# Projections and rotary embedding of the next head, issued inside the attention loop of the current one

## The chip, the cores and the metric

One Trainium2 chip, all 8 cores. Each core runs the same program on its own half of one latent request and on two context requests; no core waits for another. The time is device microseconds of the slowest core, from runs of the whole layer. Engines are called as in the profile: PE (TensorE), ACT (ScalarE), DVE (VectorE), POOL (GpSimd), SP (SyncE).

## The reference, cut to what matters

One layer over latent tokens (4 requests of 4096) and context tokens (16 of 256), model width 1024. Input projection, then two groups side by side: differential attention with 8 heads, and a bidirectional gated linear recurrence (RG-LRU); both are gated with SiLU, concatenated and projected out. The part that the change touches is the attention:

```
h = rms_norm(x, g_pre) * (1 + scale) + shift
q, k, v, g_att, x_lru, g_lru = split(h @ w_in)
q, k = axial_rope(q), axial_rope(k)          # latent tokens only
k_all, v_all = concat(cache_k, k), concat(cache_v, v)
s = einsum('bqhmd,bkhmd->bhmqk', q, k_all) / sqrt(64)   # two maps m per head
p = softmax(s);  a = p[:, :, 0] - lam * p[:, :, 1]
o = einsum('bhqk,bkhe->bqhe', a, v_all)
att = rms_norm(o, g_subln) * (1 - lam_init) * silu(g_att)
```

Context tokens attend to their own request only, without rotary embedding; their keys and values are outputs too.

## The kernel before

A core owns 2048 latent queries, all 4096 latent keys of that request, 512 cached keys, and 512 context tokens (two requests of 256). It runs in four parts: modulation and normalised input, transposed into `hT` (bf16, model width on the partitions, lines 312 to 399); eight heads of attention in order (lines 501 to 607); eight blocks of the recurrence; the output projection. Between parts stands a fence over all engines.

Every engine runs its instructions in the order in which the Python program adds them (`P.add`); semaphore waits are worked out from reads and writes of named tiles and PSUM banks (`Prog.add`, line 51). So the order of the text is the order of each queue: an instruction that waits holds up everything behind it on its engine. DMAs are issued by SP or by POOL and stand in those queues.

One head has five stages, one after the other:

1. POOL loads the weights of head h+1 (`load_head_w`, `wA`, two buffers), this head's cached keys (`ckb`, in its bf16 form) and cached values. PE transposes the cached keys into bank 7, DVE copies them to `kT`.
2. Rope (lines 524 to 536): 12 groups of 512 tokens, 8 for K and 4 for Q. Eight matmuls of 512 columns make one group in a PSUM bank; ACT copies it to bf16 (`qb`), DVE multiplies it by the cosine (`rt1`); PE multiplies `qb` with a permutation matrix (`pmat`) into a second bank, DVE multiplies that by the signed sine (`rt2`), POOL adds both into `kT` or `qT`. The permutation of one group is issued after the projections of the next (`rope_finish`), and groups alternate between two pairs of banks. The cosine and sine tables (2 MB each) lie in SBUF from the start on (`cosT`, `sinT`).
3. V (lines 538 to 557): for the core's own 16 token tiles V and the gate together, 256 columns a matmul, for the other 16 tiles V alone, 128 columns. Banks 0 to 3 take turns. ACT and DVE copy V to `vh` and work out the gate (tanh, then a product) in `gatt`.
4. Prompt (lines 559 to 577): Q, K, and K, V and gate by token tile for the context tokens.
5. Attention (`attention_jobs`, line 436): four jobs of 512 latent queries with 36 key tiles, then two context jobs of 256 queries with 2 key tiles: 148 key tiles in one list. For each key tile PE makes the scores of both maps (`issue_S`, 64 rows each, two banks of 0 to 3), ACT the exponential of both in one instruction of 1024 columns, and PE 8 matmuls of 129 columns with V (`issue_AV`), into banks 4 to 6. Scores are issued two key tiles ahead. At the end of a job (`finish`, line 475) DVE copies banks 4 to 6 away, and normalises and subtracts the two maps.

Then follows the norm of the head (lines 591 to 607): DVE squares and sums, ACT takes a square root, DVE scales, PE transposes five groups into bank 7, DVE copies them and SP writes them to `mix_d`.

Names: `mm` matmul, `tr` transpose, `dve`, `act`, `pool` one instruction of that engine, `bank(i)` PSUM bank i.

Of the kernel before, what the change touches and what calls it, by code (L numbers as in the profile page):

```python
# [187 lines left out]
def build_program():  # L188
# [311 lines left out]

    for h in range(8):
        w = wA[h % 2]
        wk = ("wA", h % 2)
        if h + 1 < 8:
            load_head_w(h + 1)
        dma("gpsimd", ckb, ck_v[:, :, h * 128:(h + 1) * 128], [], ["ckb"], "ckb")
        dma("gpsimd", vh[:, 0:4, 0:128], cv_v[:, :, h * 128:(h + 1) * 128], [], [("vh", "c")], ("vh", "c"))
        for t in range(4):
            tr(bank_bf(7)[:, t * 128:(t + 1) * 128], ckb[:, t, :], ["ckb"], [("ps", 7)])
        dve("tensor_copy", [("ps", 7)], [("kT", "c")], kT[:, 0:512], bank_bf(7)[:, 0:512])  # L510
        note('h%d rope' % h)
        def rope_finish(gi):
            isq = gi >= 8
            g = gi - 8 if isq else gi
            pb = (gi % 2) * 2
            s_ = gi % 2
            mm(bank(pb + 1), pmat, qb[s_], True, True, [("qb", s_), "pmat"], [("ps", pb + 1)])
            dve("tensor_tensor", [("ps", pb + 1), "sinT"], [("rt2", s_)], rt2[s_], bank(pb + 1), sinT[:, g * 512:(g + 1) * 512], ALU.mult)
            if isq:
                pool("tensor_tensor", [("rt1", s_), ("rt2", s_)], [("qT", g)], qT[:, g * 512:(g + 1) * 512], rt1[s_], rt2[s_], ALU.add)  # L520
            else:
                pool("tensor_tensor", [("rt1", s_), ("rt2", s_)], [("kT", g)], kT[:, 512 + g * 512:512 + (g + 1) * 512], rt1[s_], rt2[s_], ALU.add)

        for gi in range(12):
            isq = gi >= 8
            g = gi - 8 if isq else gi
            c0 = 0 if isq else 128
            pb = (gi % 2) * 2
            s_ = gi % 2
            for kc in range(8):  # L530
                mm(bank(pb), w[:, kc, c0:c0 + 128], hT[:, kc, g * 512:(g + 1) * 512], kc == 0, kc == 7, [wk, ("hT", g)], [("ps", pb)])
            if gi >= 1:
                rope_finish(gi - 1)
            act(qb[s_], bank(pb), AF.Copy, [("ps", pb)], [("qb", s_)])
            dve("tensor_tensor", [("ps", pb), "cosT"], [("rt1", s_)], rt1[s_], bank(pb), cosT[:, g * 512:(g + 1) * 512], ALU.mult)
        rope_finish(11)
        note('h%d v' % h)
        for i0 in range(0, 16, 2):
            pb = (i0 // 2) % PBMOD
            for ii in range(2):  # L540
                i = i0 + ii
                for kc in range(8):
                    mm(bank(pb)[:, ii * 256:(ii + 1) * 256], hT[:, kc, i * 128:(i + 1) * 128], w[:, kc, 256:512], kc == 0 and ii == 0, kc == 7,
                       [wk, ("hT", i // 4)], [("ps", pb)], skip=True)
            pv = bank(pb).rearrange("p (a b) -> p a b", a=2)
            dve("tensor_copy", [("ps", pb)], [("vh", (4 + i0) // 4), "vhx"], vh[:, 4 + i0:6 + i0, 0:128], pv[:, :, 0:128])
            act(gatt[:, i0:i0 + 2, :], pv[:, :, 128:256], AF.Tanh if EXPT != 'B' else AF.Identity, [("ps", pb)] + (["vhx"] if EXPT == 'A' else []), [("gatt", i0 // 4)], scale=0.5)
            dve("scalar_tensor_tensor", [("gatt", i0 // 4), ("ps", pb)], [("gatt", i0 // 4)], gatt[:, i0:i0 + 2, :], gatt[:, i0:i0 + 2, :], 1.0,
                pv[:, :, 128:256], ALU.add, ALU.mult)
        for i0 in range(16, 32, 4):  # L550
            pb = (i0 // 4) % 4
            for ii in range(4):
                i = i0 + ii
                for kc in range(8):
                    mm(bank(pb)[:, ii * 128:(ii + 1) * 128], hT[:, kc, i * 128:(i + 1) * 128], w[:, kc, 256:384], kc == 0 and ii == 0, kc == 7,
                       [wk, ("hT", i // 4)], [("ps", pb)], skip=True)
            act(vh[:, 4 + i0:8 + i0, 0:128], bank(pb).rearrange("p (a b) -> p a b", a=4), AF.Copy, [("ps", pb)], [("vh", (4 + i0) // 4)])
        note('h%d prompt' % h)
        for kc in range(8):
            mm(bank(0), w[:, kc, 0:128], hT[:, kc, T_S:T_S + T_P], kc == 0, kc == 7, [wk, ("hT", 8)], [("ps", 0)])  # L560
        for kc in range(8):
            mm(bank(1), w[:, kc, 128:256], hT[:, kc, T_S:T_S + T_P], kc == 0, kc == 7, [wk, ("hT", 8)], [("ps", 1)])
        act(qTp, bank(0), AF.Copy, [("ps", 0)], ["qTp"])
        dve("tensor_copy", [("ps", 1)], ["kTp"], kTp, bank(1))
        for i in range(4):
            pb = 2 + i % 2
            for kc in range(8):
                mm(bank(pb)[:, 0:384], hT[:, kc, T_S + i * 128:T_S + (i + 1) * 128], w[:, kc, 128:512], kc == 0, kc == 7,
                   [wk, ("hT", 8)], [("ps", pb)])
            dve("tensor_copy", [("ps", pb)], ["nk_st"], nk_st[:, i, :], bank(pb)[:, 0:128])  # L570
            dve("tensor_copy", [("ps", pb)], ["nv_st"], nv_st[:, i, :], bank(pb)[:, 128:256])
            act(vp[:, i, 0:128], bank(pb)[:, 128:256], AF.Copy, [("ps", pb)], [("vp", i // 2)])
            act(gatt[:, 16 + i, :], bank(pb)[:, 256:384], AF.Tanh, [("ps", pb)], [("gatt", 4)], scale=0.5)
            dve("scalar_tensor_tensor", [("gatt", 4), ("ps", pb)], [("gatt", 4)], gatt[:, 16 + i, :], gatt[:, 16 + i, :], 1.0,
                bank(pb)[:, 256:384], ALU.add, ALU.mult)
# [392 lines left out]
```

How the kernel before makes its waits and increments, by code:

```python
                def run(eng):  # L131
                    waited = {}
                    for op in per_eng[ename]:
                        for d in op.deps:
                            k = ("dma", d.dma_key) if d.is_dma else ("eng", d.eng)
                            if waited.get(k, 0) >= d.ordinal:
                                continue
                            waited[k] = d.ordinal
                            eng.wait_ge(sems[k], d.ordinal)
                        ins = op.fn(eng)
                        if op.signal:
                            k = ("dma", op.dma_key) if op.is_dma else ("eng", op.eng)
                            ins.then_inc(sems[k], 16 if op.is_dma else 1)
                    for k, v in cnt.items():
                        if k[0] == "dma" and dma_owner.get(k[1]) == ename and waited.get(k, 0) < v:
                            eng.wait_ge(sems[k], v)
```

## Time and profile before

| | us |
|---|---|
| median of 3 runs | 3059.72 (3059.52 to 3062.37) |
| profiled execution | 3062.08 |
| its span, slowest core (core 4) | 3060.6 |
| spans of the 8 cores | 3049.5 to 3060.6 |
| PE busy | 2228.4 |
| ACT busy | 1744.9 |
| DVE busy | 1086.7 |
| POOL busy | 458.8 |

The profile shows one execution on its slowest core. PE is the matmul unit; its weight loads stand apart as PEld and overlap with it. Matmuls are pipelined, so a matmul's own duration is longer than its distance to the next one: read distances, or busy time over a count. PEclk is the granted share of TensorE's clock, 1.00 for 2.4 GHz and 0.50 for 1.2 GHz. In a timeline, a row is a run of like instructions: start, length, engine, source line, operation, output and input, count; in brackets the idle time before it and what ended it. Nearly all instructions are recorded under the lines of the helpers (L243 `mm`, L247 `tr`, L251 `act`, L257 `dve` and `pool`, L267 and L269 `dma`), so stages are told apart by time and shape.

### The profile page before, as it was taken

The numbers are of one execution on the slowest core, as the hardware profiler recorded it, in microseconds if no ns is written. First come the engines' busy times: TensorE is split into PE (matmuls) and PEld (weight loads), VectorE is DVE, ScalarE is ACT, GpSimd is POOL, SyncE is SP. The second block draws the span as 40 slices with busy tenths as digits, with TensorE's granted clock in tenths as the row PEclk, the third lists the DMA queues.
The fourth block names the chain that finished last, engine by engine and source line by source line (L and its number), as shares of the span: only waits on it lengthen the run. The fifth ranks groups of instructions, "written<-read, shape, count | busy, mean of one in ns | idle before, by whom it ended". The sixth has DMA issues, their size and how long they took to land.

```text
span 3060.6 us, 50636 instructions; the slowest of 8 cores (3049.5 to 3060.6 us)
## 1 busy us (share of the span) xinstructions
PE 2228.4 (73%) x17988; PEld 1306.9 (43%) x18064; DVE 1086.7 (36%) x2018; ACT 1744.9 (57%) x2315; POOL 458.8 (15%) x390
## 2 busy tenths in 40 slices
PE   5357996995995995995995995993566555556198
PEld 5345553563663663663663663662222222112043
DVE  0333115115115115115115115114566666676211
ACT  0541891891891792792792792692565556656111
POOL 1002101101101101101101101100122222222133
PEclk9998997997997997997997997996777776677599
DMA  5631100100100100100100000002000000000576
GB/s 169 218 110 34 24 3 9 24 4 9 24 3 9 24 3 10 24 3 10 24 3 10 10 3 10 8 1 37 0 16 16 16 16 10 6 16 9 105 196 189
DMA packets 94820, 108.42 MB, mean 35 GB/s; under 512 B 53616, under 2 KB 76400, under 8 KB 94064
## 3 DMA queue, kind: packets, MB, share of 16 engines
q0 software_dynamic: 35584, 51.42, 7.8%
q1 hardware_dynamic: 58992, 53.78, 6.0%
q8 instruction: 150, 2.46, 0.3%
q14 instruction: 94, 0.77, 0.1%
HBM read 98.91 MB, written 26.23 MB: 41 GB/s over the span
## 4 chain that ended last, share of the span: by engine, by line
PE 62%; DVE 12%; ACT 10%; issue 9%; DMA 5%; POOL 1%; DVEq 1%; ACTq 0%; SPq 0%; POOLq 0%
PE psum L243 61%; DVE arena L257 12%; ACT arena L251 8%; ACT arena L253 1%; DMA arena<-w_ada 1%; ACT L251 1%; DMA arena<-w_out 1%; DMA arena<-mix_d 1%; PE psum L247 1%; DVEq L139 1%; POOL arena L257 1%; DMA arena<-w_lru 0%; DMA arena<-ck 0%; ACTq L139 0%; DMA mix_d<-arena 0%
## 5 line engine op out<-in xcount | busy, mean ns | idle before, releaser
L243 PE MATMUL psum<-arena 128*128 128x129 bf16 (+7 forms) x17508 | 2163.9, 282 | 507.9 <-DVE arena L257 277.7
L243 PEld LDWEIGHTS psum<-arena 128*128 128x128 bf16 (+2 forms) x17584 | 1262.7, 102 | 1409.0 <-issue 940.1
L251 ACT ACTIVATE arena<-psum 128x1024 bf16<-128x1024 f32 (+5 forms) x1568 | 1266.4, 948 | 630.0 <-PE psum L243 508.6
L257 POOL TENSOR_TENSOR arena<-arena 128x512 bf16<-128x512 f32 (+5 forms) x276 | 384.9, 1398 | 1157.3 <-DVE arena L257 758.6
L257 DVE COPY arena<-psum 128x128 f32<-128x128 f32 (+4 forms) x240 | 99.1, 424 | 1027.0 <-PE psum L243 958.6
L257 DVE SCALAR_TENSOR_TENSOR arena<-arena 128x128 bf16<-128x128 f32 (+6 forms) x473 | 253.3, 544 | 189.7 <-ACT arena L251 110.9
L247 PE MATMUL psum<-arena 128*128 128x128 bf16 x480 | 64.5, 304 | 311.8 <-DVE arena L257 293.0
L251 ACT ACT_TABLE_LOAD x67 | 86.0, 1283 | 321.1 <-DVE arena L257 174.8
L251 ACT ACTIVATE arena<-arena 128x512 f32<-128x512 f32 (+5 forms) x276 | 169.0, 632 | 103.9 <-DVE arena L257 85.4
L251 ACT ACTIVATE arena<-psum,arena 128x512 f32<-128x512 f32 (+2 forms) x292 | 176.4, 639 | 78.2 <-DVE arena L257 41.5
L257 DVE TENSOR_TENSOR arena<-psum,arena 128x512 f32<-128x512 f32 (+2 forms) x201 | 127.5, 673 | 190.6 <-PE psum L243 160.8
L247 PEld LDWEIGHTS psum<-arena 128*128 128x128 bf16 x480 | 44.5, 133 | 331.7 <-issue 331.7
L257 DVE TENSOR_TENSOR_SCAN arena<-arena 128x1024 f32<-128x1024 f32 (+2 forms) x72 | 132.5, 1867 | 5.3 <-DVE arena L257 0.9
L257 DVE TENSOR_SCALAR arena<-arena 128x128 f32<-128x128 f32 (+6 forms) x323 | 106.3, 330 | 40.0 <-DVE arena L257 6.8
L253 ACT ACTIVATE arena<-psum 128x1024 bf16<-128x1024 f32 x20 | 20.5, 1024 | 171.3 <-PE psum L243 171.3
L257 DVE SCALAR_TENSOR_TENSOR arena<-arena,psum 128x256 f32<-128x256 f32 (+2 forms) x136 | 62.9, 468 | 143.4 <-ACT arena L251 143.4
L267 POOL DMA_DIRECT2D arena<-cv x8 | 6.0, 749 | 697.0 <-PE psum L243 697.0
L257 DVE TENSOR_TENSOR arena<-arena 128x1024 f32<-128x1024 f32 (+3 forms) x131 | 100.8, 790 | 27.2 <-ACT arena L251 22.1
L257 DVE RECIPROCAL arena<-arena 128x1 f32<-128x1 f32 (+3 forms) x112 | 20.8, 186 | 209.7 <-ACT arena L251 204.8
L257 DVE TENSOR_SCALAR arena<-psum,arena 128x512 f32<-128x512 f32 (+2 forms) x116 | 74.4, 641 | 26.5 <-ACT arena L251 17.2
L257 DVE CAST arena<-psum 128x256 bf16<-128x256 f32 (+1 forms) x72 | 32.5, 452 | 87.9 <-PE psum L243 87.3
L269 POOL DMA_DIRECT2D arena<-w_ada x12 | 10.7, 894 | 210.6 <-PE psum L243 204.6
(26 smaller groups left out, 197.5 us busy)
## 6 DMA issues: line engine op xcount, KB each, us to landing
arena<-xs SPq DMA_DIRECT2D x48, 512.0 KB, 4.6
arena<-w_ada POOLq DMA_DIRECT2D x12, 1024.0 KB, 6.2
arena<-mix_d SPq DMA_DIRECT2D x20, 512.0 KB, 6.7
arena<-w_att POOLq DMA_DIRECT2D x8, 1024.0 KB, 10.4
y_s<-arena POOLq DMA_DIRECT2D x16, 512.0 KB, 5.4
mix_d<-arena SPq DMA_DIRECT2D x48, 128.0 KB, 1.7
arena<-xp SPq DMA_DIRECT2D x8, 512.0 KB, 4.2
arena<-w_lru POOLq DMA_DIRECT2D x8, 512.0 KB, 8.0
```

Source lines behind the costliest of these rows:

```text
L139: eng.wait_ge(sems[k], d.ordinal)
L243: P.add("tensor", lambda e: e.matmul(out, lhsT=lhsT, rhs=rhs, start=start, stop=stop, skip_group_check=skip), reads, writes)
L247: P.add("tensor", lambda e: e.transpose(out=out, in_=in_, identity=ident), list(reads) + ["ident"], writes)
L251: P.add("scalar", lambda e: e.activation(out=out, in_=in_, func=func, scale=scale, bias=bias), reads, writes)
L253: P.add("scalar", lambda e: e.activation(out=out, in_=in_, func=func, scale=scale, bias=bias, accum_out=accum), reads, writes)
L257: P.add(eng, lambda e: getattr(e, name)(*args, **kw), reads, writes)
L267: P.add(eng, lambda e: e.dma_start(out=out, in_=in_, max_dma_last_dim=4096), reads, writes, dma_key=key)
L269: P.add(eng, lambda e: e.dma_start(out=out, in_=in_), reads, writes, dma_key=key)
```

## The change

Buffers `kT`, `qT` and `vh` become two each; the resident tables `cosT` and `sinT` go, and per group two slices of 512 columns are loaded by SP (`ct`, `sn`, two buffers each).

Stages 1 to 3 for latent tokens become a generator `gen_proj(h)` that uses bank 7 alone: cached keys and values, 12 rope groups (projection, then the bf16 copy, now on DVE, and the cosine product, then permutation and sine product in the same bank, then the sum on POOL), and V for all 32 token tiles in 8 groups of 4, without the gate. A `yield` stands after every second matmul of a rope group, after every sixth of V, and twice after each step of DVE. Stage 4 and the gate of the core's own 16 tiles (128 columns a matmul) become `tail_proj(h)`.

Before the heads, `gen_proj(0)` runs through. For each head: `tail_proj(h)`, then the load of the weights of head h+2, then attention, in which after each key tile from the third on (`idx >= 2`) the generator of head h+1 is advanced by one step; what is left of it is run after the last key tile. The last head has no generator. `finish` and the norm are as before.

```
-    cosT = ar.alloc([T_S], F32)
-    sinT = ar.alloc([T_S], F32)
-    dma("gpsimd", cosT, rope_cos, [], ["cosT"], "cosT")
-    dma("gpsimd", sinT, rope_ssin, [], ["sinT"], "sinT")
...
+    kT = [ar.alloc([512 + T_S], BF16) for _ in range(2)]
+    qT = [ar.alloc([T_OWN], BF16) for _ in range(2)]
+    vh = [ar.alloc([36, 130], BF16) for _ in range(2)]
...
+    def gen_proj(h):
+        st_ = h % 2
+        w = wA[st_]
...
+        dma("gpsimd", ckb, ck_v[:, :, h * 128:(h + 1) * 128], [], ["ckb"], "ckb")
+        dma("gpsimd", vh_[:, 0:4, 0:128], cv_v[:, :, h * 128:(h + 1) * 128], [], [("vh", st_, "c")], ("vhc", st_))
+        for t in range(4):
+            tr(bank_bf(7)[:, t * 128:(t + 1) * 128], ckb[:, t, :], ["ckb"], [("ps", 7)])
+        dve("tensor_copy", [("ps", 7)], [("kT", st_, "c")], kT_[:, 0:512], bank_bf(7)[:, 0:512])
+        yield
+        yield
+        for gi in range(12):
+            isq = gi >= 8
+            g = gi - 8 if isq else gi
+            c0 = 0 if isq else 128
+            s_ = gi % 2
+            dma("sync", ct[s_], rope_cos[:, g * 512:(g + 1) * 512], [], [("ct", s_)], ("ct", s_))
+            dma("sync", sn[s_], rope_ssin[:, g * 512:(g + 1) * 512], [], [("sn", s_)], ("sn", s_))
+            for kc in range(8):
+                mm(bank(7), w[:, kc, c0:c0 + 128], hT[:, kc, g * 512:(g + 1) * 512], kc == 0, kc == 7, [wk, ("hT", g)], [("ps", 7)])
+                if kc % 2 == 1:
+                    yield
+            dve("tensor_copy", [("ps", 7)], [("qb", s_)], qb[s_], bank(7))
+            dve("tensor_tensor", [("ps", 7), ("ct", s_)], [("rt1", s_)], rt1[s_], bank(7), ct[s_], ALU.mult)
+            yield
+            yield
+            mm(bank(7), pmat, qb[s_], True, True, [("qb", s_), "pmat"], [("ps", 7)])
+            dve("tensor_tensor", [("ps", 7), ("sn", s_)], [("rt2", s_)], rt2[s_], bank(7), sn[s_], ALU.mult)
+            if isq:
+                pool("tensor_tensor", [("rt1", s_), ("rt2", s_)], [("qT", st_, g)], qT_[:, g * 512:(g + 1) * 512], rt1[s_], rt2[s_], ALU.add)
+            else:
+                pool("tensor_tensor", [("rt1", s_), ("rt2", s_)], [("kT", st_, g)], kT_[:, 512 + g * 512:512 + (g + 1) * 512], rt1[s_], rt2[s_], ALU.add)
+            yield
+            yield
+        cnt_ = 0
+        for f in range(8):
+            for ii in range(4):
+                i = f * 4 + ii
+                for kc in range(8):
+                    mm(bank(7)[:, ii * 128:(ii + 1) * 128], hT[:, kc, i * 128:(i + 1) * 128], w[:, kc, 256:384], kc == 0 and ii == 0, kc == 7,
+                       [wk, ("hT", i // 4)], [("ps", 7)], skip=True)
+                    cnt_ += 1
+                    if cnt_ % 6 == 0:
+                        yield
+            dve("tensor_copy", [("ps", 7)], [("vh", st_, 1 + f)], vh_[:, 4 + f * 4:8 + f * 4, 0:128], bank(7).rearrange("p (a b) -> p a b", a=4))
+            yield
+            yield
+
+    def tail_proj(h):
...
+        act(qTp, bank(0), AF.Copy, [("ps", 0)], ["qTp"])
+        dve("tensor_copy", [("ps", 1)], ["kTp"], kTp, bank(1))
+        for i in range(4):
+            pb = 2 + i % 2
...
+            dve("tensor_copy", [("ps", pb)], ["nk_st"], nk_st[:, i, :], bank(pb)[:, 0:128])
+            dve("tensor_copy", [("ps", pb)], ["nv_st"], nv_st[:, i, :], bank(pb)[:, 128:256])
+            dve("tensor_copy", [("ps", pb)], [("vp", i // 2)], vp[:, i, 0:128], bank(pb)[:, 128:256])
+            act(gatt[:, 16 + i, :], bank(pb)[:, 256:384], AF.Tanh, [("ps", pb)], [("gatt", 4)], scale=0.5)
...
+        for f in range(4):
+            pb = f % 2
+            for ii in range(4):
+                i = f * 4 + ii
+                for kc in range(8):
+                    mm(bank(pb)[:, ii * 128:(ii + 1) * 128], hT[:, kc, i * 128:(i + 1) * 128], w[:, kc, 384:512], kc == 0 and ii == 0, kc == 7,
+                       [wk, ("hT", i // 4)], [("ps", pb)], skip=True)
+            gsl = gatt[:, f * 4:f * 4 + 4, :].rearrange("p a b -> p (a b)")
+            act(gsl, bank(pb), AF.Tanh, [("ps", pb)], [("gatt", f)], scale=0.5)
+            dve("scalar_tensor_tensor", [("gatt", f), ("ps", pb)], [("gatt", f)], gsl, gsl, 1.0, bank(pb), ALU.add, ALU.mult)
+
+    def attention_jobs(jobs, filler):
...
             issue_AV(idx)
-
+            if filler is not None and idx >= 2:
+                next(filler, None)
+        if filler is not None:
+            for _ in filler:
+                pass
+
+    load_head_w(1)
+    for _ in gen_proj(0):
+        pass
     for h in range(8):
...
+        tail_proj(h)
+        if h + 2 < 8:
+            load_head_w(h + 2)
...
-        attention_jobs(jobs)
+        attention_jobs(jobs, gen_proj(h + 1) if h + 1 < 8 else None)
```

## Rows read from the trace of the kernel before

**Rows 1.** The page: busy us, share, instructions; granted clock in 40 slices.

```profile
PE 2228.4 (73%) x17988; PEld 1306.9 (43%) x18064; DVE 1086.7 (36%) x2018; ACT 1744.9 (57%) x2315; POOL 458.8 (15%) x390
...
PEclk9998997997997997997997997996777776677599
```

**Rows 2.** Head 1 by stage: length, busy PE, PEld, DVE, ACT, POOL; PEclk, DMA.

```profile
492.09:518.13 26.04, 25.26 (x105) 10.92 (x107) 14.66 (x24) 7.17 (x12) 12.68 (x10) 0.92 0.01 4
518.13:539.41 21.28, 21.28 (x257) 19.76 (x257) 7.51 (x18) 6.15 (x12) 2.50 (x2) 1.00 0.01 2
539.41:548.84 9.43, 8.83 (x48) 4.36 (x48) 2.72 (x10) 2.53 (x8) 0.00 (x0) 1.00 0.00 0
548.84:690.90 142.06, 135.07 (x1457) 84.02 (x1456) 17.98 (x53) 135.49 (x150) 9.56 (x6) 1.00 0.09 15
690.90:724.47 33.57, 4.62 (x32) 3.00 (x34) 22.23 (x57) 1.50 (x2) 0.00 (x0) 0.50 0.05 17
```

**Rows 3.** Timeline, ACT, the second job of attention of head 0.

```profile
354.05 33.10 ACT L251 ACTIVATE arena<-psum 128x1024 bf16<-128x1024 f32 x36 [0.82 <-PE psum L243]
```

**Rows 4.** Timeline, all engines, end of the first job of head 0.

```profile
350.94 0.69 PEld L243 LDWEIGHTS psum<-arena 128*128 128x128 bf16 x10 [0.23 <-issue]
351.40 1.76 DVE L257 COPY arena<-psum 128x387 f32<-128x387 f32 x3 [35.06 <-PE psum L243]
...
353.82 0.66 PEld L243 LDWEIGHTS psum<-arena 128*128 128x128 bf16 x10 [0.23 <-issue]
...
354.70 0.66 PEld L243 LDWEIGHTS psum<-arena 128*128 128x128 bf16 x10 [0.23 <-issue]
...
356.86 0.35 DVE L257 SCALAR_TENSOR_TENSOR arena<-arena 128x128 f32<-128x128 f32 x1
```

**Rows 5.** Groups by shape, PE, 498 to 539.3: count, busy us, mean ns, idle.

```profile
L243 PE MATMUL psum<-arena 128*128 128x512 bf16 x89 | 19.9, 379 | 0.8 <-ACT arena L251 0.7
...
L243 PE MATMUL psum<-arena 128*128 128x128 bf16 x128 | 7.3, 219 | 0.0
```

**Rows 6.** Timeline, last transposes of head 1 and cached keys of head 2.

```profile
722.16 0.59 PE L247 MATMUL psum<-arena 128*128 128x128 bf16 x4 [0.81 <-DVE arena L257]
...
724.47 1.06 PE L243 MATMUL psum<-arena 128*128 128x512 bf16 x2 [0.22 <-issue]
```

**Rows 7.** Groups by shape, DVE, 253 to 339.

```profile
L257 DVE TENSOR_TENSOR arena<-psum,arena 128x512 f32<-128x512 f32 x24 | 15.5, 685 | 10.9 <-PE psum L243 7.0 <-ACT arena L251 3.8 <-DVE arena L257 0.2
...
L257 DVE CAST arena<-psum 128x512 bf16<-128x512 f32 x1 | 0.7, 692 | 9.1 <-PE psum L243 9.1
```

**Rows 8.** Timeline, the context jobs at the end of head 1.

```profile
693.19 1.11 PE L243 MATMUL psum<-arena 128*128 128x129 bf16 x8 [4.60 <-DVE arena L257]
...
698.78 0.35 DVE L257 SCALAR_TENSOR_TENSOR arena<-arena 128x128 f32<-128x128 f32 x1
```

**Rows 9.** DMA issues: queue, count, KB each, median us to landing.

```profile
arena<-w_att POOLq DMA_DIRECT2D x8, 1024.0 KB, 10.4
...
nk<-arena POOLq DMA_DIRECT2D x8, 256.0 KB, 2.8
...
arena<-ck POOLq DMA_DIRECT2D x8, 128.0 KB, 10.2
```

**Rows 10.** Timeline, start of head 0.

```profile
246.11 0.77 POOL L267 DMA_DIRECT2D arena<-ck  x1
...
257.03 0.59 PE L247 MATMUL psum<-arena 128*128 128x128 bf16 x4 [18.72 <-DMA arena<-ck]
```

**Rows 11.** Three stretches: the start of head 1, two in the recurrence.

```profile
492.09:496.30 4.21, 4.21 (x10) 1.47 (x10) 0.53 (x2) 0.60 (x1) 0.00 (x0) 0.50 0.06 20
2190.00:2200.00 10.00, 6.15 (x16) 1.92 (x16) 6.57 (x8) 9.25 (x15) 5.06 (x6) 0.50 0.00 1
2176.00:2182.00 6.00, 2.17 (x10) 0.78 (x8) 4.51 (x4) 3.11 (x3) 0.42 (x1) 1.00 0.00 0
```

**Rows 12.** Timeline, ACT, V stage of head 1.

```profile
520.76 1.28 ACT L251 ACT_TABLE_LOAD   x1 [2.99 <-POOL arena L257]
```

More of the change, by code:

```diff
@@ L401, in build_program @@
     ar.off = cbase
-    kT = ar.alloc([512 + T_S], BF16)
-    qT = ar.alloc([T_OWN], BF16)
-    vh = ar.alloc([36, 130], BF16)
+    kT = [ar.alloc([512 + T_S], BF16) for _ in range(2)]
+    qT = [ar.alloc([T_OWN], BF16) for _ in range(2)]
+    vh = [ar.alloc([36, 130], BF16) for _ in range(2)]
     ckb = ar.alloc([4, 128], BF16)
@@ L413, in build_program @@
     rt1 = [ar.alloc([512], F32) for _ in range(2)]
+    rt2 = [ar.alloc([512], F32) for _ in range(2)]
     qb = [ar.alloc([512], BF16) for _ in range(2)]
-    rt2 = [ar.alloc([512], F32) for _ in range(2)]
+    ct = [ar.alloc([512], F32) for _ in range(2)]
+    sn = [ar.alloc([512], F32) for _ in range(2)]
     o_all = ar.alloc([20, 128], F32)
@@ L423, in build_program @@
     mixo = [ar.alloc([512], BF16) for _ in range(2)]
-    pool("memset", [], ["vh1"], vh[:, :, 128:130], 1.0)
+    for st_ in range(2):
+        pool("memset", [], [("vh1", st_)], vh[st_][:, :, 128:130], 1.0)
     pool("memset", [], ["vp1"], vp[:, :, 128:130], 1.0)
@@ L431, in build_program @@
     nv_v = nv.rearrange("(t p) f -> p t f", p=128)
-    ecount = [0]
-    scount = [0]
-    def attention_jobs(jobs):
+    def gen_proj(h):
+        st_ = h % 2
+        w = wA[st_]
+        wk = ("wA", st_)
+        kT_, qT_, vh_ = kT[st_], qT[st_], vh[st_]
+        dma("gpsimd", ckb, ck_v[:, :, h * 128:(h + 1) * 128], [], ["ckb"], "ckb")
[41 more added lines that the diff above has]
+            yield
@@ L499, in attention_jobs @@
             issue_AV(idx)
-    for h in range(8):
[L502 to L575, printed above, removed]
-        dma("gpsimd", nk_v[:, :, h * 128:(h + 1) * 128], nk_st, ["nk_st"], [], "nk_out")
-        dma("gpsimd", nv_v[:, :, h * 128:(h + 1) * 128], nv_st, ["nv_st"], [], "nv_out")
@@ L578, in build_program @@
+            if filler is not None and idx >= 2:
[6 more added lines that the diff above has]
+        pass
+    for h in range(8):
+        st_ = h % 2
+        tail_proj(h)
+        if h + 2 < 8:
+            load_head_w(h + 2)
         note('h%d attn' % h)
-        kt_list = [(kT[:, t * 128:(t + 1) * 128], ("kT", "c")) for t in range(4)] + \
-                  [(kT[:, 512 + i * 128:512 + (i + 1) * 128], ("kT", i // 4)) for i in range(32)]
@@ L581, in build_program @@
-        v_list = [(vh[:, t, 0:129], ("vh", "c")) for t in range(4)] + [(vh[:, 4 + i, 0:129], ("vh", (4 + i) // 4)) for i in range(32)]
+        kT_, qT_, vh_ = kT[st_], qT[st_], vh[st_]
+        kt_list = [(kT_[:, t * 128:(t + 1) * 128], ("kT", st_, "c")) for t in range(4)] + \
+                  [(kT_[:, 512 + i * 128:512 + (i + 1) * 128], ("kT", st_, i // 4)) for i in range(32)]
+        v_list = [(vh_[:, t, 0:129], ("vh", st_, "c")) for t in range(4)] + [(vh_[:, 4 + i, 0:129], ("vh", st_, 1 + i // 4)) for i in range(32)]
@@ L582, in build_program @@
         jobs = []
         for qg in range(4):
-            jobs.append((kt_list, v_list, qT[:, qg * 512:(qg + 1) * 512], 512, qg * 4, [("qT", qg), "vh1"]))
+            jobs.append((kt_list, v_list, qT_[:, qg * 512:(qg + 1) * 512], 512, qg * 4, [("qT", st_, qg), ("vh1", st_)]))
         for s in range(2):
```

13 lines of the change are left out of this document (added).

## The prediction

> **What bounds the kernel now.** I read the page first [rows 1]: PE is busy 73% of the span, no engine is near 100%, and the clock line shows no stage of the heads that is slow throughout. The average says little, so I cut one head (h=1, 492.09 to 724.47, 232.4 us; the eight start at 257.8 and then every 231.5 to 233) into its stages [rows 2]. Rope projections (26.0), V with the gate columns (21.3) and the prompt part (9.4) are PE: 25.3 of 26.0, 21.3 of 21.3, 8.8 of 9.4. In attention (142.1) PE shows 135.1 and ACT 135.5: two engines close to full, and the question of this case is which has room. The last 33.6 (norm, transposes) belong to DVE.
>
> In attention ACT makes 36 exponentials in 33.10 us, 0.919 each, without a gap [rows 3]. PE, just after a job's end, when ACT is the late one, goes from one key tile to the next in 0.88 (weight loads at 353.82 and 354.70) [rows 4]. So ACT ends the step, but PE is only 0.04 behind it: the busy 135.1 is nearly real. At a job's end PE waits for three DVE copies: the weight loads from 350.94 to 353.82 are two steps in 2.88, so this step is 2.0 instead of 0.88. PE needs 35 x 0.88 + 2.0 = 32.8 per job, and a job takes 33.10 + 0.82 = 33.9 [rows 3]: 1.1 of room per job, four jobs, 4.4 per head. That is all that attention has to offer.
>
> A rule speaks for more room. The Trainium skill ("Perfetto Trace Analysis", Identifying the Most-Contended Engine) says that matmul busy time is a poor measure of headroom and that the busy share of weight loads should be taken. Here that is 84.0 of 142.1, 59% [rows 2], which would leave 58 us per head, more than all that is moved in. The 0.88 contradicts it [rows 4]; what it would give is the first rival.
>
> **The change, part by part**, per head, from PE's time unless said otherwise.
>
> (a) Moved into attention: 12 groups of 8 projections and one rotation, 108 matmuls of 512 columns, at 19.9/89 = 0.224 [rows 5]: 24.2. V: 256 matmuls of 128 columns at 7.3/128 = 0.057 [rows 5]; of the 146 filler calls (key tiles 2 to 147) 98 go to the cache transposes and the rope groups (2 + 12 x 8), so 48 remain; V groups 0 to 5 (192 matmuls, 10.9) go in before the last long job ends. Four transposes, 0.6 [rows 6]. Sum 35.7.
>
> (b) Room used: -4.4. The steps with a filler matmul then take 0.88 + 0.45, the empty ones are PE's as well, since ACT has caught up. Net 31.3.
>
> (c) DVE at a job's end. The rotation matmul waits for a cast and a cosine product on DVE (0.69 + 0.69 [rows 7]), and both write or read bank 7. In most groups PE comes to it three steps after the last projection, 2.6 us against 0.05 + 1.4 + 0.25: no wait. But a job's end puts 351.40 to 357.21 = 5.8 us of DVE work in the queue [rows 4]. Of the ends at key tiles 35, 71, 107 and 143 only that at 71 falls in a group's last projections (filler call 70 = 2 + 8 x 8 + 4): the cast is then queued behind it, ready some 7.5 us after the last AV, while PE is there after 2.4 + 2 x 0.88. Stall 3.5 (0 to 5).
>
> (d) The rest of the generator. V group 6 fits into the 4.6 that PE idles before the last prompt job [rows 8]: free. Its copy stands in DVE behind that job's work (to 699.1), then group 7 (32 matmuls), then its copy, and only then the norm's DVE work. Clock: the stretch 690.90 to 724.47 is at 0.50, 1.2 GHz [rows 2], after PE's idling, so group 7 takes 32 x twice 0.057 = 3.6: 0.7 + 0.2 + 3.6 + 0.2 + 0.7 = 5.4 (at 2.4 GHz 3.8). I take 5.4.
>
> (e) The cached keys. Filler call 1 issues their load on POOL and PE's transposes follow at once. POOL's queue holds, ahead of it, the weight load for head h+2, which cannot start before the last gate matmul has read the same buffer. In before the same pair stands in the same order: the 128 KB of cached keys take 10.2 to land, the weights 10.4, while a 256 KB store from POOL takes 2.8 [rows 9]; at the first head PE got them 10.9 after the load's issue at 246.11 [rows 10]. So they are there about 0.25 + 0.87 + 10.9 = 12 after the last gate matmul. PE reaches the transposes after 1.8 (tanh and product of gate group 3, which hold bank 1) and, from there, scores 0.4, an exponential of 1.1 and three steps of 0.92 [rows 3], 4.3: 6.1. Stall 5.9, plus about 1 for the clock after such a gap: 7 (4.5 to 9.5), in heads 0 to 5; head 6 has no weight load and no stall. Queued behind PE there: everything, ACT first, which has two tiles left.
>
> (f) Removed outside, heads 1 to 7: 26.0 + 21.3 = 47.3, and the transposes of cached keys with their wait for a copy (722.16 + 0.59 to 724.47 [rows 6]): 1.7. Added back: the gates alone, 128 matmuls of 128 columns: 7.3. The prompt part is now first after the gap: the clock needs 4.2 at 1.2 GHz [rows 11] as rope did, so 16 matmuls take 5.5 instead of 3.4; its four token tiles took 6.1. The first tanh after the norm's square root needs a table load, 1.28 on ACT [rows 12], hidden under V before; now it stands between DVE's copies and the release of a bank with only two banks: with one more DVE copy, 7.4 instead of 6.1. The first scores wait for gate group 3: +1.1. From 724.47 to the first scores: -1.7 + 5.5 + 7.4 + 7.3 + 1.1 = 19.6, before 56.75 (548.84): -37.2 (-34 to -39). If ACT's moved copies (0.6 each) cost DVE nothing, it is since DVE has 18.0 of 142 to do in attention.
>
> (g) Head 0 has no attention to hide in, and one bank instead of four. A group goes: 8 matmuls, cast, product, rotation, product, in one chain. At 1.2 GHz 3.6 + 0.05 + 1.45 + 0.25 + 0.55 + 0.69 + 0.3 = 6.9, at 2.4 GHz 5.0; times 12: 83 or 60. V: 8 x (1.8 + 1.2) = 24, cold 37. Which clock, the nearest rows tell only in part: at 2176 to 2182 PE worked 2.2 of 6 us at 2.4 GHz, and from 2190 to 2200 6.2 of 10 at 1.2 GHz, in bursts with waits between them as here [rows 11]. I take rope at 1.2 and V at 2.4 GHz: 107. With prompt and gates (18.2) and 1.1: 126.3 against 56.7 before: +69.6 (+46 to +83).
>
> (h) Cosine and sine are loaded per group by SP, 2 x 256 KB, two groups ahead (16 steps), against 2.8 for 256 KB [rows 9]: nothing, and even twice that is covered. The two 2 MB loads leave the start, where they stood before the last of the modulation weights: -1 (0 to -3). Everything after the heads is unchanged.
>
> Sum: 7 x (31.3 + 3.5 + 5.4) = 281.4; 6 x 7 = 42; 7 x -37.2 = -260.4; +69.6; -1. Together +131.6. The profiled execution is 3062.08 (span 3060.6, 1.5 around it) and 2.4 above the median 3059.72, so 3062.1 + 131.6 - 2.4 = 3191. The moved matmuls almost balance what leaves (219 against 260); the waits that come with them, and head 0, make the loss.
>
> **Rivals.** 1. PE has room in attention: the step's 0.88 would hold time that filler matmuls can use. Then the net 31.3 of (a) and (b) is zero: 3191 - 219 = 2972, a gain. It decides from 131.6 / 7 = 18.8 hidden of the 31.3: a key tile with 0.45 of filler would then take 1.1 instead of 1.33. For it: weight loads busy 59%. Against: 0.88 with ACT late, row after row. 5%.
> 2. The waits don't come: the keys land early, DVE slips the cast in, head 0 stays warm: -42 - 24.5 - 11 - 23 = 3090; with the low ends of (f) and (g) besides, about 3065. Against: the queues are in order and the code's order fixes them. 12%.
> 3. The clock: gaps of 3 to 7 us come into each head's attention, which has PEclk 1.00 now [rows 2]. If each of the two gaps cost a stretch like the 4.2 at 1.2 GHz and the idle DVE waits at the other job ends added one more each, three more times 2 us more in 7 heads, 42: 3233; should it stay down for half of attention, 70 us x 0.5 x 7 = 245 more. 6%.
>
> **Numbers.** Forecast, slower for the reasons above, 77%. A kernel of this spread can be told from no change at 0.2%, about 6 us. Faster: 5% (rival 1) and 3% of rival 2; same 4%; slower 88%. The range from 3105 to 3250 takes in the low ends (-15 for e, -24 c, -11 d, -23 g: 3118) and the high ones (+15, +10, +13, +21 for f: 3250).
>
> **What would show it.** A head period of about 242 instead of 232 (heads 1 to 5: +31.3 + 3.5 + 5.4 + 7 - 37.2 = +10), head 0 longer by 117, head 7 shorter by 37; from the first scores to the norm 189 instead of 142; in attention ACT idle behind PE rather than back to back; one PE wait for the cached keys of 5 to 7 per head, absent in head 6; head 0's projections 107 instead of 47. Wrong would be: key tile steps that stay at 0.92 with filler in them (rival 1), transposes without a wait, or a head period at or below that of before.

## The result and the profile after

The changed kernel takes 3192.8 us (median of 10 runs) where the kernel before takes 3061.4 (10 runs, taken with them): a ratio of 1.042, 95% interval 1.0395 to 1.0442, so 131 us slower. The forecast was 3191. Some runs of most kernels here were disturbed on one half of the chip: they stand in these two medians, but not in the ratio and in no comparison or range below.

The profiled execution of after spans 3190.1 us, 129.5 more than before. Its page, busy time and granted clock in 40 slices:

```profile
PE 2289.2 (72%) x19088; PEld 1307.4 (41%) x19088; DVE 1169.5 (37%) x2114; ACT 1727.5 (54%) x2123; POOL 456.7 (14%) x389
...
PEclk9995799799799799799899899898777777777599
```

Against [rows 1] the shares hardly move, and the page alone would not tell where the time went. The fourth digit of the clock is 5 and was 8: that is head 0, whose projections now run alone ahead of everything. The stages tell the rest. Columns as in [rows 2]: first head 0's projections, then of head 1 the prompt part with the gates, the stretch from its first scores to its last, and from there to the last copy before the norm:

```profile
255.67:363.06 107.39, 70.33 (x365) 32.72 (x366) 28.61 (x43) 0.00 (x0) 15.15 (x12) 0.57 0.20 59
604.64:624.68 20.04, 18.12 (x180) 12.24 (x178) 6.90 (x21) 4.78 (x9) 1.57 (x2) 0.91 0.30 92
624.68:808.32 183.64, 171.44 (x1764) 100.93 (x1764) 44.21 (x87) 145.17 (x148) 23.17 (x16) 0.95 0.15 37
808.32:823.54 15.22, 7.22 (x70) 6.56 (x70) 8.45 (x26) 0.60 (x1) 0.00 (x0) 0.78 0.01 2
```

In the kernel before, head 1 from first to last scores, and from there to the first scores of head 2:

```profile
548.84:688.26 139.42, 134.75 (x1455) 83.87 (x1455) 16.08 (x46) 134.89 (x149) 9.56 (x6) 1.00 0.09 15
688.26:781.06 92.80, 60.05 (x445) 38.31 (x450) 49.03 (x113) 17.94 (x35) 15.19 (x12) 0.80 0.02 8
```

From first to last scores head 1 takes 183.6, where before took 139.4; from its last scores to the next head's first scores there are 59.3, where before had 92.8. The one grew by 44.2, the other fell by 33.5: a head is 10.7 longer. In medians over the eight cores (core medians, below), the first scores of head 0 start 68.4 later (380.7 instead of 312.3), from there to the last scores of head 7 it is 59.1 more (1826.4 instead of 1767.3), and the rest is 1.2 more: 128.7.

What the 44 consist of can be read by cutting the attention stretch at its two waits:

```profile
624.68:636.10 11.42, 5.13 (x34) 2.76 (x35) 0.69 (x1) 5.50 (x6) 2.40 (x3) 0.82 0.86 115
636.10:642.00 5.90, 5.90 (x37) 3.36 (x38) 0.42 (x1) 2.77 (x3) 0.00 (x0) 0.50 0.02 2
642.00:720.00 78.00, 76.66 (x747) 41.18 (x745) 21.84 (x41) 66.29 (x68) 10.14 (x8) 1.00 0.18 55
720.00:725.30 5.30, 2.06 (x23) 1.28 (x23) 4.18 (x12) 2.05 (x3) 0.00 (x0) 0.90 0.00 0
725.30:732.00 6.70, 6.70 (x39) 3.27 (x40) 0.69 (x1) 3.07 (x3) 1.26 (x1) 0.57 0.28 81
732.00:808.30 76.30, 74.98 (x888) 49.06 (x889) 16.37 (x32) 65.49 (x67) 9.37 (x4) 1.00 0.03 9
```

In the two long pieces PE is busy 98% at 2.4 GHz: full. In the first and the fourth it waits. Behind each wait the granted clock is 0.50 and 0.57, 1.2 GHz for most of 5.9 and 6.7 us, with PE busy all the time; before had 1.00 throughout attention [rows 2]. By half of 5.9 and 43% of 6.7, these stretches cost 2.9 each on top of the waits. The waits are 3.8 and 3.2 us; with the 31.3 that the prediction had for the moved matmuls (e5 below measures that part by itself) this makes 31.3 + 3.8 + 3.2 + 5.8 = 44.1.

The first wait, in the timeline of POOL and then of PE at the start of head 1 (start, length, what, in brackets the idle time and its end):

```profile
625.25 0.90 POOL L267 DMA_DIRECT2D arena<-w_att  x1 [5.29 <-PE psum L243]
626.14 0.78 POOL L267 DMA_DIRECT2D arena<-ck  x1
...
636.10 0.58 PE L247 MATMUL psum<-arena 128*128 128x128 bf16 x4 [3.81 <-DMA arena<-ck]
```

POOL holds the weight load back until the last gate matmul is done, the load of 128 KB of cached keys goes out behind it, and the four transposes get the keys 10.0 after their issue. PE stands 3.8 there, and ACT 4.7 behind PE.

The second, at the end of the second long job of head 1 (timeline of DVE and PE):

```profile
723.59 0.35 DVE L257 SCALAR_TENSOR_TENSOR arena<-arena 128x128 f32<-128x128 f32 x1
723.86 0.68 DVE L257 CAST arena<-psum 128x512 bf16<-128x512 f32 x1
724.46 0.68 DVE L257 TENSOR_TENSOR arena<-psum,arena 128x512 f32<-128x512 f32 x1
...
725.28 2.00 PE L243 MATMUL psum<-arena 128*128 128x512 bf16 x10 [3.21 <-DVE arena L257]
```

The cast and the cosine product of a rope group stand in DVE's queue behind the scaling of the job that has just ended; the rotation matmul waits 3.2 for them, and ACT 3.8 for scores that are queued behind the rotation.

Where nothing waits, the steps are as long as PE's work in them. Weight loads of PE in the third job of head 1 (the rows left out are those of the scores, 64 rows each):

```profile
742.22 0.57 PEld L243 LDWEIGHTS psum<-arena 128*128 128x128 bf16 x10 [0.23 <-issue]
...
743.53 0.66 PEld L243 LDWEIGHTS psum<-arena 128*128 128x128 bf16 x10 [0.23 <-issue]
744.41 0.66 PEld L243 LDWEIGHTS psum<-arena 128*128 128x128 bf16 x10 [0.23 <-issue]
```

A key tile with filler takes 743.53 - 742.22 = 1.31, one without 744.41 - 743.53 = 0.88. ACT, which ran without a gap before [rows 3], now waits for PE ahead of 41 of 67 tiles, mostly where filler has lengthened PE's step (groups by shape, ACT, from 725.3 to 808; behind the last stroke the idle time and what ended it):

```profile
L251 ACT ACTIVATE arena<-psum 128x1024 bf16<-128x1024 f32 x67 | 66.8, 1023 | 15.5 <-PE psum L243 15.2
```

At the end of a head the rest of the generator is drained ahead of the norm (timeline, DVE and PE):

```profile
819.34 0.68 DVE L257 CAST arena<-psum 128x512 bf16<-128x512 f32 x1
...
820.17 3.37 PE L243 MATMUL psum<-arena 128*128 128x128 bf16 x32 [3.95 <-DVE arena L257]
...
824.26 0.68 DVE L257 TENSOR_TENSOR arena<-arena 128x512 f32<-128x512 f32 x1
```

The cast at 819.34 is the copy of V group 6, the 32 matmuls are group 7. The norm's first operation at 824.26 follows that cast by 4.9. And head 0's projections go through one bank, one chain per group (timeline, PE, one of twelve; DVE's operations between them are left out):

```profile
260.78 0.59 PE L243 MATMUL psum<-arena 128*128 128x512 bf16 x1 [1.54 <-DVE arena L257]
...
262.31 3.57 PE L243 MATMUL psum<-arena 128*128 128x512 bf16 x8 [0.94 <-DVE arena L257]
...
267.43 0.59 PE L243 MATMUL psum<-arena 128*128 128x512 bf16 x1 [1.54 <-DVE arena L257]
```

From rotation to rotation 6.65, and eight matmuls in 3.57 are 0.45 each, twice the 0.224 of [rows 5]: 1.2 GHz.

### The profile page after: what moved, and what is told of

Read it like the earlier page. It is cut to its first block, busy times and chain, and to the rows that moved or that the text cites. A ratio compares the mean times of both kernels' runs of the same rounds, so it can differ in the third digit from the quotient of the medians.

```text
span 3190.1 us, 52849 instructions; the slowest of 8 cores (3178.0 to 3190.1 us)
## 1 busy us (share of the span) xinstructions
PE 2289.2 (72%) x19088; PEld 1307.4 (41%) x19088; DVE 1169.5 (37%) x2114; ACT 1727.5 (54%) x2123; POOL 456.7 (14%) x389
## 4 chain that ended last, share of the span: by engine, by line
PE 61%; DVE 13%; issue 9%; ACT 9%; DMA 6%; POOL 1%; DVEq 1%; ACTq 0%; SPq 0%; POOLq 0%
PE psum L243 61%; DVE arena L257 13%; ACT arena L251 6%; DMA arena<-ck 2%; ACT L251 2%; ACT arena L253 1%; DMA arena<-w_out 1%; DMA arena<-mix_d 1%; DMA arena<-w_ada 1%; PE psum L247 1%; DVEq L139 1%; POOL arena L257 0%; POOL arena L267 0%; DMA arena<-w_lru 0%; DMA mix_d<-arena 0%
## 5 line engine op out<-in xcount | busy, mean ns | idle before, releaser
L243 PE MATMUL psum<-arena 128*128 128x129 bf16 (+6 forms) x18608 | 2227.0, 284 | 583.6 <-DVE arena L257 373.6
L251 ACT ACTIVATE arena<-psum 128x1024 bf16<-128x1024 f32 (+3 forms) x1376 | 1249.0, 952 | 748.5 <-PE psum L243 706.6
L257 DVE CAST arena<-psum 128x512 bf16<-128x512 f32 (+1 forms) x200 | 125.1, 626 | 814.9 <-PE psum L243 814.9
L257 DVE TENSOR_TENSOR arena<-psum,arena 128x512 f32<-128x512 f32 (+2 forms) x201 | 135.4, 674 | 239.3 <-PE psum L243 239.3
L257 DVE COPY arena<-psum 128x387 f32<-128x387 f32 (+4 forms) x240 | 99.0, 424 | 309.1 <-PE psum L243 174.9
L269 POOL DMA_DIRECT2D nk<-arena x8 | 6.5, 814 | 726.7 <-DVE arena L257 726.7
L257 DVE SCALAR_TENSOR_TENSOR arena<-arena,psum 128x512 f32<-128x512 f32 (+1 forms) x104 | 58.0, 564 | 134.3 <-ACT arena L251 134.3
L257 DVE TENSOR_SCALAR arena<-psum,arena 128x512 f32<-128x512 f32 (+2 forms) x116 | 74.4, 642 | 26.3 <-ACT arena L251 17.4
```

Of the source, the lines that this page charges most:

```text
L243: P.add("tensor", lambda e: e.matmul(out, lhsT=lhsT, rhs=rhs, start=start, stop=stop, skip_group_check=skip), reads, writes)
L251: P.add("scalar", lambda e: e.activation(out=out, in_=in_, func=func, scale=scale, bias=bias), reads, writes)
L257: P.add(eng, lambda e: getattr(e, name)(*args, **kw), reads, writes)
L269: P.add(eng, lambda e: e.dma_start(out=out, in_=in_), reads, writes, dma_key=key)
```

## The experiments

Six of them take the changed kernel apart (e1 to e6), three ask where the kernel before really has room (e7 to e9). The times of e1 to e6 are set against the 3192.8 of after. "Scores stretch" is from a head's first scores to its last, the gap from there to the next head's first scores. The kernel before, run beside these kernels, took 3062.3 to 3062.8 (e1 to e4), 3062.3 to 3067.7 (e5 to e8) and 3059.8 to 3064.2 (e9), so some 5 us between two kernels' times can come from the runs alone.

**e1: the keys' load ahead of the weights'.** The loads of cached keys and values leave the generator and are issued before the gates and the weight load of the next head but one.

```
+    load_ck(0)     # load_ck: the two loads that gen_proj issued
...
     for h in range(8):
...
+        if h + 1 < 8: load_ck(h + 1)
         tail_proj(h)
         if h + 2 < 8: load_head_w(h + 2)
```

> The load of the next head's cached keys and values stands on POOL ahead of the context part, so ahead of the weight load for head h+2; nothing else differs from the changed kernel (3192.8). Theory (PE is the full engine in attention, and its wait for the keys is on the path): PE's wait at the cached-key transposes, 4.0 to 6.4 us in heads 0 to 5 of the changed kernel's trace, is gone, and with it some of the clock's fall behind it: 25 to 40 us less, 3153 to 3168. Rival (ACT, two key tiles ahead, and the waits behind it absorb the stall): within 8 us of 3193.

Measured: 3160.0 to 3162.0, 31 less, as the theory had it. The profile has no wait of PE for the keys left. In core medians the scores stretches of heads 0 to 5, those with a weight load, lost 43, 7.2 each, where the waits themselves are 27 on the slowest core; the gaps between heads gave back 7 of it and start and rest 2, for which the edit has no reason. The load's place in POOL's queue is the cause, and the clock behind the wait is part of the price.

**e2: head 0 on four banks.** Its projections are issued as in the kernel before, rotating through banks 0 to 3. With the banks come that kernel's order (the rotation behind the next group's projections) and its bf16 copy on ACT; cosine and sine still come in slices.

```
-    for _ in gen_proj(0): pass
+    proj0()      # the loops of the kernel before, without the gate columns
```

> Head 0's projections, which run before any attention, use four banks in turn, the rotation of a group issued after the next group's projections and the bf16 copy on ACT, as in the kernel before; cosine and sine still come in slices. Theory: the one-bank chain of head 0 (107 us in the changed kernel's trace, 255.7 to 363.1) goes back to 26 + 15 to 45 us and the clock stays at 2.4 GHz: 55 to 66 us less, 3127 to 3138. Rival (the slices of cosine and sine, loaded two groups ahead, set the pace of the groups when nothing else does): 25 to 45 us less.

Measured: 3127.6 to 3128.7, 65 less, as the theory had it. The same work as in the first line of stages above, in columns as there:

```profile
262.20:310.38 48.18, 41.31 (x366) 25.20 (x365) 21.29 (x32) 7.17 (x12) 15.21 (x12) 0.94 0.48 132
```

48 instead of 107, at a clock of 0.94 instead of 0.57. The chain through the single bank is the cause: without it PE has work at hand, and the granted clock comes with it. Banks, order and the copy's engine changed together and are not told apart. The rival is right in a small part: DVE waits 11.8 us in all for slices of the sine (seven waits, up to 3.0), and the rope part takes 33.9 (262.20 to 296.14), where four banks with resident tables took 26.0 [rows 2]. In core medians the first scores come 59 earlier (322.0 instead of 380.7); another 7.6 lie in the heads, which the edit does not touch, and there PE's waits for the keys happened to be shorter, 20.9 in six heads instead of 26.3.

**e3: the scaling at a job's end in pieces.** DVE's pairs that scale a finished job are issued one per key tile, from the third on, instead of all at once.

```
             for qs in range(nqs):
-                dve("tensor_scalar", ...)
-                dve("scalar_tensor_tensor", ...)
+                pend.append(pair)      # pair() issues these two
...
             issue_AV(idx)
+            wait_[0] -= 1              # 4 at a job's end
+            if pend and wait_[0] <= 0:
+                pend.pop(0)()
```

> At a job's end DVE still copies the three banks and works out the denominators at once; the four pairs of scaling and subtracting are issued one per key tile from the third tile on. Theory: the rotation matmul at the second job's end no longer waits 3.4 us behind 5.8 us of DVE work, nor does the clock fall behind that wait (6.8 us at 1.2 GHz in the trace): 3.4 to 6 us in each of seven heads, 24 to 42 us less, 3151 to 3169. Rival (the stall only moves to the sine product or the V copy behind the spread pairs): within 8 us of 3193.

Measured: 3163.1 to 3165.7, 29 less, 4.1 per head, as the theory had it. PE's waits for DVE fell by as much, 29, and the rotation's wait is gone in all seven heads. The waits of PE (total us, times, longest) in the changed kernel and then in e3:

```profile
PE psum L243 <- DVE arena L257: 373.6, 170, 18.7
```

```profile
PE psum L243 <- DVE arena L257: 344.7, 160, 18.7
```

In core medians all heads but the last have a scores stretch of 176 to 177 (172 where there is no wait for keys), 5.8 less on average; the gaps grew by 0.8 each. The heads together are 35 shorter. The first scores came 5.2 later, ahead of anything that the edit touches: in head 0's chain the granted clock rose to 1.00 at 303 to 352 us on the eight cores of the changed kernel, and at 348 to 358 on those of e3. The stall is the cast queued behind the scaling.

**e4: eight V matmuls per call instead of six**, so that V ends inside attention.

```
-                    if cnt_ % 6 == 0:
+                    if cnt_ % 8 == 0:
```

> The generator pauses after every eighth V matmul instead of every sixth, so that all of it fits into the filler calls and nothing is left after the last key tile. Theory: the copy of V group 6, the 32 matmuls of group 7 at 1.2 GHz and its copy (5.3 us between DVE's last attention work and the norm) are gone, and 32 to 40 V matmuls (1.8 to 2.3 us) come into the long jobs instead: 3 to 3.5 us in each of seven heads, 21 to 25 us less, 3168 to 3172. Rival (denser V in the steps costs as much as the drain): within 8 us of 3193.

Measured: 3180.5 and 3186.7, 6 to 12 less, short of the theory's 21 to 25, and one of them within the rival's 8; with two runs 6 us apart the size is not settled. In the profile the drain is gone: in core medians the gaps are 54.4 instead of 59.0 on average, and the scores stretches grew by 1.9 on average (0 to 3.8), so that the heads' part is 17.7 shorter, near the theory. But the recurrence and the rest behind the heads took 982 instead of 977, and the start 2 more. The kernel does nothing else there; why it took longer stays open.

**e5: all four together.**

> The four edits together: keys loaded first, head 0 on four banks, the job's end spread over key tiles, V in eights. Theory (each wait stands on PE's path by itself): the sum of the four, 3192 - 31 - 64 - 28 - 12 = 3057, 3040 to 3070, so the moved work without its waits is worth about nothing against the kernel before (3062). Rival (one wait only moves behind the next, so they don't add): 3080 or more. Second rival (there is room in attention once the waits are gone): below 3030.

Measured: 3038.0 to 3040.9, at the low edge of the theory's 3040 to 3070, a ratio to the kernel before of 0.9915 (0.9895 to 0.9934), so less than 1% faster. In core medians the span is 151.6 shorter than after's, and the four singles add up to 140.6: the waits cost PE time one by one, and none merely moved behind the next. Head 1's scores stretch:

```profile
553.45:726.92 173.47, 168.66 (x1815) 101.23 (x1815) 45.55 (x89) 144.07 (x148) 23.14 (x16) 0.99 0.17 40
```

With the waits gone the clock is 0.99 and PE is busy 97% of it. The stretch is still 34 longer than before: that is the moved matmuls. PE is full, so another order of the same work within attention has little left to gain.

**e6: two of eight projection matmuls.** Heads 1 to 7 issue two of the eight matmuls of each sum, so part of the projections is left out.

```
+                if h == 0 or kc in (0, 7):
                     mm(...)
```

> The changed kernel, but in heads 1 to 7 only 2 of the 8 projection matmuls of each rope group and 2 of the 8 of each V tile are made; this leaves out part of the projections. All waits, DVE and DMA work stay. Theory (PE is full in attention, every filler matmul is paid): 72 x 0.224 + 144 x 0.057 = 24.3 us less in each of seven heads, 170 less, and 6 more from V groups 6 and 7 at the end: 3192 - 176 = 3016, 2990 to 3040. Rival (PE has room in attention, the waits alone make it longer): within 40 us of 3192.

Measured: 3011.8 to 3016.4, where the theory had 3016. Head 1's scores stretch:

```profile
604.88:764.37 159.49, 142.66 (x1525) 87.63 (x1544) 43.90 (x86) 139.86 (x148) 23.17 (x16) 0.96 0.19 43
```

159.5 instead of 183.6: taking away three quarters of the moved projections gives back 24, and 72 of 512 columns at 0.224 with 144 of 128 at 0.057 [rows 5] are 24.3. PE had no hidden room for them, and rival 1 falls.

**e7: the norm into the rope stage of the next head.** The room of the kernel before is where PE idles, in the 33.6 of norm and transposes [rows 2]. Here, in the kernel before, the norm of head h is cut into pieces, and two are issued after each rope group of head h+1.

```
+        ng = gen_norm(h - 1) if h else iter(())
...
             dve(<cosine product of the group>)
+            next(ng, None); next(ng, None)
...
+        for _ in ng: pass     # what is left, behind the last rope group
```

> The kernel before, nothing moved into attention; instead the norm of head h (DVE squares, sums, scales; PE transposes) is issued between the rope groups of head h+1, two pieces per group, the rest right behind them. Theory (the room on PE is the norm's 33.6 us, not attention): DVE sets the rope stage at 12 x 3.2 = 38 instead of 26, the norm's stretch goes: 18 to 22 us less in each of seven heads, 2905 to 2940. Rival (bank 7, the gate's scaling on POOL and the square root in ACT's queue hold up rope as much as was saved): 3020 to 3062.

Measured: 3001.4 to 3005.3, ratio 0.980 (0.978 to 0.982): 2% faster, and neither the theory's number nor the rival's. The rope stage of head 1 (columns as for the stages):

```profile
464.78:509.65 44.87, 29.17 (x130) 11.73 (x129) 39.51 (x71) 8.56 (x14) 14.97 (x12) 0.92 0.03 9
```

And DVE's groups by shape in the same kernel from 450 to 740 (count, busy us, mean ns, idle):

```profile
L257 DVE SCALAR_TENSOR_TENSOR arena<-arena 128x128 bf16<-128x128 f32 x40 | 20.7, 531 | 2.3
L257 DVE TENSOR_TENSOR arena<-arena 128x512 f32<-128x512 f32 x10 | 12.4, 1239 | 0.0
```

The rope stage went from 26 to 45, bound by DVE (39.5 busy). The norm's squares take 1239 ns here, as against 692 at the end of a head in the kernel before, and its scaling 531 as against 350 there: beside POOL's sums of the rope groups the same operations are slower. That price was missing from the expectation.

**e8: one piece per rope group, the others between the V groups.**

```
-            next(ng, None); next(ng, None)
+            next(ng, None)            # and one or two after each V group
```

> As the kernel that lays the norm between the rope groups, but one piece per rope group and the rest between the V groups, where DVE has more room. Theory: rope 30 instead of 38, V up by 1 or 2: 25 to 30 us less per head than before, 2850 to 2890. Rival (the scaling pieces wait for V's gates, which write the same buffer, and hold them up): no better than with two pieces per rope group.

Measured: 2946.7 to 2978.3, ratio 0.965 (0.958 to 0.972): better, short of the number. With a piece of the norm in it a gated V group takes DVE 2.1 us, 0.6 of them waiting for ACT's tanh, against 1.8 on PE, so the pieces piled up, and the transposes at the end held the groups without gates:

```profile
502.97:520.82 17.85, 12.94 (x149) 12.29 (x150) 6.71 (x19) 2.73 (x6) 0.00 (x0) 0.71 0.11 38
```

PE is busy 12.9 of 17.9 there, at a clock of 0.71.

**e9: V without gates first.** The four groups without gate columns, which need no DVE, go ahead of the eight with them; the norm's scaling stands beside the first, its transposes beside the second.

```
+        for i0 in range(16, 32, 4): <V groups without gates>; 2 or 3 pieces
         for i0 in range(0, 16, 2):  <V groups with gates>; 1 piece
-        for i0 in range(16, 32, 4): <V groups without gates>; 2 pieces
```

> As the kernel that lays the norm between rope and V groups, but V for the other 16 token tiles, which has no gate and leaves DVE free, comes ahead of V with the gates; the scaling pieces stand beside it, the five transposes beside the gated groups. Theory (in the run before, DVE took 2.1 us per gated group against PE's 1.8 and its backlog held up the transposes, which stood PE in the groups behind): PE's waits there (3.4 and 1 us and a clock at 1.2 GHz behind them) go, 5 to 8 us less in each of seven heads, 2895 to 2915. Rival (the backlog only moves to the gated groups): within 15 us of the run before, 2948.

Measured: 2890.4 to 2893.0, ratio 0.944 (0.942 to 0.946), faster than both kernels and just below the theory's 2895 to 2915. Head 1: rope, V, V with gates, prompt, attention:

```profile
459.20:487.56 28.36, 25.67 (x111) 10.55 (x109) 26.74 (x46) 8.62 (x14) 12.69 (x10) 0.95 0.00 1
487.56:494.70 7.14, 7.14 (x129) 7.14 (x128) 6.33 (x13) 1.79 (x3) 2.54 (x2) 1.00 0.01 2
494.70:511.27 16.57, 15.42 (x152) 13.50 (x149) 9.98 (x28) 4.57 (x9) 0.00 (x0) 1.00 0.12 41
511.27:520.97 9.70, 9.07 (x51) 4.46 (x49) 3.82 (x13) 2.32 (x8) 0.00 (x0) 1.00 0.00 1
520.97:660.45 139.48, 134.66 (x1455) 83.91 (x1455) 16.03 (x46) 134.88 (x149) 9.60 (x6) 1.00 0.09 15
```

Attention is as long as before, every projection stage is close to PE's own time, and the gap between two heads' scores is 67.8 instead of 92.6 (core medians).

## Why the prediction was right, point by point

**(a), (b): the moved matmuls and PE's room.** Steps of 1.31 with filler and 0.88 without, forecast 1.33 and 0.88. e5 has the whole of V inside and grew by 34, where 31.3 and the V groups 6 and 7 (64 at 0.057, 3.6) make 34.9. The Trainium skill ("Perfetto Trace Analysis", Identifying the Most-Contended Engine) judges TensorE's headroom by MFU (the share of the peak arithmetic rate) and by the busy share of weight loads. The second, on which rival 1 stood, does not tell the room in this stage: weight loads are busy 101 of 173 in e5, 58%, and PE is full.

**(c): the rotation behind a job's end.** Right in place, and 3.2 for 3.5 in length, once in each of seven heads. Too small as a price: the clock behind it cost another 2.9, which I had put into rival 3 and not into the sum. Taking the wait away (e3) gave 4.1 per head in time and 5.8 in the scores stretch.

**(d): the drain.** 4.9 for 5.4, with group 7's 32 matmuls in 3.37 at the lower clock, forecast 3.6. (At 2.4 GHz my own terms add up to 3.6 and not to the 3.8 that I wrote; only the 11 of rival 2 rests on it.)

**(e): the keys.** The wait came in six heads and not in head 6; 27 in all, 4.5 each (3.7 to 6.2; only two reach the 5 to 7 of my list), where I had 5.9, in part because the keys landed 10.0 after their issue instead of 10.9. The clock behind it cost 2.9 instead of 1. Together 7.4; by e1 5.2 in time and 7.2 in the scores stretch. The term was 7: near, by two errors that cancel.

**(f): what leaves.** From the norm's first operation to the next head's first scores 43.3, where before had 81.8 (699.23 to 781.06): -38.5 for -37.2. The row of before:

```profile
699.23 0.69 DVE L257 TENSOR_TENSOR arena<-arena 128x512 f32<-128x512 f32 x1
```

**(g): head 0.** 107.4 for 107, out of rope 80 (83) and V 27 (24): I had V at 2.4 GHz, and three of its eight groups ran at 1.2 GHz, 32 matmuls in 3.57 instead of 1.95. Two errors of 3 us cancel. The first scores came 68.4 later, and (g) and (h) together were 68.6, but that is luck too: in core medians it took 64.1 more from the first projection to the first scores (121.3 instead of 57.2; 119 to 126 on the eight cores), where I had 69.6, and the first projection started 4.2 later, where (h) had it 1 earlier. Why the start is later stays open. The slices themselves cost the changed kernel nothing, as (h) had it: no wait of PE or DVE for them shows in its profile, whereas the faster groups of e2 had to wait.

**The sum.** On the slowest core heads 0 to 5 repeat after 240.6 to 244.1 (242), head 6 after 235.3 (235). The places and the mechanism were right; that 131.6 came so near to 129.5 is in part luck. In head 1 the clock behind the two waits cost 5.8, where the sum had 1. Against that the waits were 2.4 shorter (3.8 and 3.2 for 5.9 and 3.5), and the gap between heads fell by 33.5, where (d) and (f) made it 31.8. One line of my own list was wrong: from first scores to the norm I wrote 189 instead of 142. The 142 ends with the last long work of attention, not with the norm, whose first operation comes at 699.23, 150.4 after the first scores; after has 199.6 (624.68 to 824.26). The growth, 49, is near the 47 forecast. Two smaller slips change nothing: head 1 of the kernel before starts 234.3 after head 0 (257.83 to 492.09), outside the 231.5 to 233 that I gave, and the cold 37 for V in (g) is 38 by its own terms.

**Rivals.** Rival 1 fell by the steps, by e5 and by e6. Rival 2 failed as each of its waits came; e1 to e4 take them away by hand, and e5's 3040 lies below its 3065 to 3090 mostly since four banks in head 0 gave 65, where the rival counted 23 for the clock alone. Rival 3 is half right: both waits bring a stretch at 1.2 GHz, but the clock comes back after 6 to 7 us, and the other job ends bring none that shows in the long pieces above.

## What to carry to other kernels

Moving work into another stage gains only the room of the fullest engine there, read as the distance between starts where the other engine is the late one; here that was 4 of 36 us per head, and the room was in the norm, where PE stood idle. For each instruction that is moved, look at what stands ahead of it, and of its operands, in every in-order queue: a load of 128 KB and a cast of 0.7 us cost PE waits of a fifth of what was moved, and the matmuls behind them paid nearly as much again at the lower clock.

## What the runs showed of the hardware that was not expected

DVE slows down beside POOL when both read two operands from SBUF. The timeline of DVE and POOL in e9's rope stage:

```profile
464.67 0.68 DVE L257 TENSOR_TENSOR arena<-arena 128x512 f32<-128x512 f32 x1
...
468.06 1.27 POOL L257 TENSOR_TENSOR arena<-arena 128x512 bf16<-128x512 f32 x1 [0.70 <-DVE arena L257]
468.31 1.57 DVE L257 TENSOR_TENSOR arena<-arena 128x512 f32<-128x512 f32 x1
```

The same product takes 0.68 alone and 1.57 when it starts 0.25 into POOL's sum: it ends 0.55 after POOL does, about as if it had waited for it. In heads 1 and 2 of e7 and e9 fifteen such products start inside a sum of POOL; they take 1.44 to 1.57, and every one ends 0.54 or 0.55 after POOL. In e7 one starts 0.04 ahead of POOL's sum, and there it is POOL that takes longer:

```profile
706.60 0.68 DVE L257 TENSOR_TENSOR arena<-arena 128x512 f32<-128x512 f32 x1
706.64 1.77 POOL L257 TENSOR_TENSOR arena<-arena 128x512 bf16<-128x512 f32 x1 [2.49 <-DVE arena L257]
```

The products that read one operand from PSUM keep their 0.68. The Trainium skill ("SBUF — State Buffer", SBUF: two separate sides) says that a DVE operation with two SBUF inputs and a GpSimd operation that reads SBUF take turns at one pair of ports, each for a whole instruction; the trace agrees.

And in a stage where PE is full at 2.4 GHz, one wait of 3 to 4 us is followed by some 6 us at 1.2 GHz with PE busy throughout: nearly as much again as the wait. In head 1 that is 636.10 to 642.00 at 0.50 and 725.30 to 732.00 at 0.57.
